# Packing high and rest parts side by side in TensorE, with moved state buffers and earlier level decays

**Profile.** The page is one execution under the profiler, slowest core; times in us unless marked ns, Lnnn a source line. Parts: engine busy times, 40 slices in busy tenths (PEclk is TensorE's granted clock), DMA queues, the critical chain, the costliest instruction groups (busy, mean ns, idle before and its releaser), DMA issues.

```text
span 2207.8 us, 33858 instructions
## 1 busy us (share of the span) xinstructions
PE 2109.7 (96%) x14354; PEld 1843.1 (83%) x14354; DVE 1560.2 (71%) x1794; ACT 1140.1 (52%) x1139; POOL 122.1 (6%) x187
## 2 busy tenths in 40 slices
PE   8899999999999999989899999999999999999995
PEld 8788768889999988878688899788888888888884
DVE  5665846856644356566457666789898998989896
ACT  6464334332443336643323332677777677777773
POOL 1001021000000010001120000000000000000000
PEclk9999999999999999999899999899999999999998
DMA  6334625855344423335426845699999999999991
GB/s 184 97 103 110 199 69 175 275 170 164 107 153 153 136 88 113 112 95 149 157 66 231 266 134 173 249 374 358 358 358 359 357 372 355 361 353 366 362 359 69
DMA packets 291879, 479.43 MB, mean 217 GB/s; under 512 B 18106, under 2 KB 160714, under 8 KB 291720
## 3 DMA queue, kind: packets, MB, share of 16 engines
q1 hardware_dynamic: 280668, 445.45, 59.2%
q0 software_dynamic: 10960, 31.73, 4.2%
q10 hardware_dynamic: 92, 0.00, 0.0%
HBM read 443.81 MB, written 31.23 MB: 215 GB/s over the span
## 4 chain that ended last, share of the span: by engine, by line
PE 81%; DVE 9%; DMA 5%; ACT 3%; issue 2%; POOL 0%; DVEq 0%; ACTq 0%; POOLq 0%; SPq 0%
PE bank L603 12%; PE bank L605 12%; PE bank L604 12%; PE bank L609 11%; PE bank L611 10%; PE bank L610 10%; DVE mixer_rest L1886 1%; PE bank L896 1%; DMA out_c_sample<-arena 1%; DMA weights<-in_w_in 1%; DVE arena L1953 1%; PE bank L1136 1%; DMA out_hgrn_sample<-weights 1%; PE bank L923 1%; DVE weights L2341 1%
## 5 line engine op out<-in xcount | busy, mean ns | idle before, releaser
L2082 DVE TENSOR_TENSOR unit_rest<-weights,unit_high 128x2048 fp32r<-128x2048 f32 x198 | 452.0, 2289 | 62.9 <-ACT unit_high L1491 62.0
L1491 ACT ACTIVATE unit_high<-weights 128x2048 fp32r<-128x2048 f32 x198 | 380.9, 1925 | 122.3 <-PE bank L605 122.3
L1886 DVE TENSOR_TENSOR mixer_rest<-weights,mixer_high 128x2048 fp32r<-128x2048 f32 x90 | 205.4, 2288 | 132.8 <-ACT mixer_high L1348 132.7
L603 PE MATMUL bank<-unit_high,tokens_high 128*128 128x512 f32 (+1 forms) x768 | 290.0, 378 | 0.8 <-DVE tokens_rest L2088 0.8
L604 PE MATMUL bank<-unit_rest,tokens_high 128*128 128x512 f32 (+1 forms) x768 | 285.7, 372 | 0.0
L605 PE MATMUL bank<-unit_high,tokens_rest 128*128 128x512 f32 (+1 forms) x768 | 285.6, 372 | 0.0
L609 PE MATMUL bank<-tokens_in_high,mixer_high 128*128 128x320 f32 x864 | 276.6, 320 | 3.4 <-DVE mixer_rest L1886 1.9
L610 PE MATMUL bank<-tokens_in_rest,mixer_high 128*128 128x320 f32 x864 | 270.3, 313 | 0.0
L611 PE MATMUL bank<-tokens_in_high,mixer_rest 128*128 128x320 f32 x864 | 270.3, 313 | 0.0
L1348 ACT ACTIVATE mixer_high<-weights 128x2048 fp32r<-128x2048 f32 x90 | 171.5, 1909 | 114.1 <-PE bank L611 59.5
L609 PEld LDWEIGHTS bank<-tokens_in_high,mixer_high 128*128 128x128 f32 x864 | 165.6, 192 | 11.4 <-issue 4.0
(11 more groups left out here) (465 smaller groups left out, 4188.6 us busy)
## 6 DMA issues: line engine op xcount, KB each, us to landing
weights<-in_w_in SPq DMA_DIRECT2D x72, 1024.0 KB, 5.6
weights<-in_w_ex_gate SPq DMA_DIRECT2D x67, 1024.0 KB, 7.2
weights<-in_w_ex_up SPq DMA_DIRECT2D x66, 1024.0 KB, 6.9
weights<-in_w_ex_down SPq DMA_DIRECT2D x65, 1024.0 KB, 7.0
arena<-in_w_ex_down SPq DMA_DIRECT2D x23, 1024.0 KB, 7.4
arena<-in_w_ex_up SPq DMA_DIRECT2D x22, 1024.0 KB, 7.2
arena<-in_w_ex_gate SPq DMA_DIRECT2D x21, 1024.0 KB, 7.1
weights<-in_w_ff_gate SPq DMA_DIRECT2D x11, 1024.0 KB, 5.3
```

Source lines behind the costliest of these rows:

```text
L603: nc.tensor.matmul(out, xh, wh, start=start, stop=False)
L1491: nc.scalar.activation(high[n % MOE_SPLIT], raw[n % MOE_RAW], ACT.Copy).then_inc(mo_high, 1)
L1886: nc.vector.tensor_tensor(wl, unit_at(l, *u)[0], wh, ALU.subtract).then_inc(*dv_s.done("unit rest", l, *u))
L2082: nc.vector.tensor_tensor(rest[n % MOE_SPLIT], raw[n % MOE_RAW], high[n % MOE_SPLIT], ALU.subtract)\
```

**Old kernel.**

| what | us |
|---|---|
| median of three runs | 2205.58 |
| the profiled execution's own time | 2209.66 |
| its span | 2207.8 |
| TensorE matmul busy | 2109.7 (96%) |
| TensorE weight load busy | 1843.1 (83%) |
| VectorE busy | 1560.2 (71%) |
| ScalarE busy | 1140.1 (52%) |
| GpSimd busy | 122.1 (6%) |

**Task.**

```python
def token_mixer(x, s_hgrn, c_m, n_m, m_m, conv_buf, w_in, ...):
    z = x @ w_in
    aq, af, ai, ag, bu, bv, bo, big, bfg, ga, gb = jnp.split(z, _split_points(), axis=-1)
    ...
    v_a = ai.astype(f32).reshape(bsz, seq, A_HEADS, A_DV)
    o_a, s_new = hgrn2_scan(q_a, key_a, log_f, v_a, s_hgrn.astype(f32))
    ...
    v_b = bv.astype(f32).reshape(bsz, seq, B_HEADS, B_DH)
    i_pre = big.astype(f32) + b_ig.astype(f32)
    log_fg = jax.nn.log_sigmoid(bfg.astype(f32) + b_fg.astype(f32))
    h_b, c_new, n_new, m_new = mlstm_scan(q_b, k_b, v_b, i_pre, log_fg, c_m.astype(f32), n_m.astype(f32), m_m.astype(f32))
```

**Modification.**

- For the 64 sampled tokens of `v` and `bv`, the high and the rest part of the tokens stand side by side as one stationary operand of 128 columns (`x_both`, built by GpSimd), and two matmuls per piece (weights high, weights rest) replace three. The product holds the high tokens' part on rows 0 to 63 and the rest tokens' part on rows 64 to 127; ScalarE copies the lower rows out and VectorE adds them to the upper (`values`).
- For the gates, the high and rest parts of all eight columns stand side by side (`gates_both`, 16 columns): 16 matmuls per layer fill one bank, ScalarE copies it out, and a small matmul for each gate (`add_parts`) adds the two parts. One projection step moves to between the two.
- The HGRN2 states get other ring slots, one of them new (over part of `vTok`), and another load order. The mLSTM states are loaded and stored in two halves of two heads each.
- ScalarE issues the exponentials of a level one level further ahead.

```diff
@@ -133,7 +133,9 @@
 
     out, w, first, last = [], 0, MIXER.index(("ga", 0, 0)), MIXER.index(("C", DB - 1, 0))
     for n, (name, i, _) in enumerate(MIXER):
-        if n < first:
+        if name == "S":
+            out.append((0, RING + 1, 2, 0)[i])
+        elif n < first:
             out.append(n % RING)
         elif name == "C":
             out.append(RING - 1 + i % 2)
@@ -149,9 +151,9 @@
     for i in range(1, DB):
         at = MIXER.index(("C", i, 0))
         out[at], out[at + 1] = at + 1, at
-    for i in (2, 3):
-        at = MIXER.index(("S", i, 0))
-        out[at], out[at + 1] = at + 1, at
+    at = MIXER.index(("S", 0, 0))
+    out[at:at + 8] = [MIXER.index(u) for u in (("S", 0, 0), ("S", 1, 0), ("bv", 0, 0), ("S", 2, 0), ("bv", 0, 1), ("bv", 1, 0),
+                                               ("S", 3, 0), ("bv", 1, 1))]
     return out
...
@@ -362,8 +364,9 @@
         oAl = rounded("hgrn_out_rest", a_o, KC, T)
         mix_high = [rounded("mixer_high0", 4 * UNIT, UNIT, base=weights_at), rounded("mixer_high1", 5 * UNIT, UNIT, base=weights_at)]
         mix_high = mix_high + [rounded("mixer_high2", a_row + P, UNIT), rounded("mixer_high3", a_kt, UNIT), rounded("mixer_high4", a_att, UNIT)]
-        gwh = rounded("gates_high", a_att, KC, 8)
-        gwl = rounded("gates_rest", a_att + 64, KC, 8)
+        gates_both = rounded("gates_both", a_x + 9792, KC, 16)
+        gwh, gwl = gates_both[:, :, 0:8], gates_both[:, :, 8:16]
+        gate_parts = view(a_row + 2 * T, T, rows=16)
 
...
         vB = view(a_vb, 3, D)
+        x_both = {"v": rounded("sampled_tokens", a_vb, KC, P), "bv": rounded("sampled_tokens_kept", a_att, KC, P)}
+        v_low = {("v", i): vB[0:NS, 2, 0:512] for i in range(2)}
+        v_low |= {("bv", i): view(a_x + 4608, 512, rows=NS) for i in range(2)}
         kTB = view(a_u, 3, D)
...
-        ring = ring + [view(a_row, UNIT)]
+        ring = ring + [view(a_row, UNIT), view(a_v, UNIT)]
...
+        add_parts = view(place(8), 8, rows=16)
...
@@ -716,9 +725,16 @@
                     pe.wait_ge(*dv_s.at("unit rest", l, name, i, part))
                 if part == 0:
                     claim(pe, "G" if t < 2 else "S", l, name, i, 3 + t)
-                out = of(l, name, i, 3 + t)[0:r, :]
+                if t == 2:
+                    pe.wait_ge(*po_s.at("both", l, name))
+                out = of(l, name, i, 3 + t)
                 for j in range(4):
                     k = 4 * part + j
+                    if t == 2:
+                        both = x_both[name][:, k, :]
+                        nc.tensor.matmul(out, both, wh[:, j], start=k == 0, stop=False)
+                        mm = nc.tensor.matmul(out, both, wl[:, j], start=False, stop=k == KC - 1)
+                        continue
                     mm = split_product(out, xh[:, k, t0:t0 + r], xl[:, k, t0:t0 + r], wh[:, j], wl[:, j], k == 0, k == KC - 1)
                 mm.then_inc(*pe_s.done("mm", l, name, i, m))
                 if t == 2:
@@ -777,7 +793,7 @@
 
                 pe.wait_ge(*dv_s.at("att", l, hf))
                 pe.wait_ge(*ac_s.at("cross", l, hf))
-                pe.wait_ge(*ac_s.at("v", l, "v", hf, 5))
+                pe.wait_ge(*dv_s.at("values", l, "v", hf))
...
@@ -869,14 +885,22 @@
                     out = claim(pe, "W", l, "rsB", h)
                     nc.tensor.matmul(out[:, 0:T], sel[:, h, :], rsB, start=True, stop=True).then_inc(*pe_s.done("rsB", l, h))
 
+            def gate_products(l):
+
+                pe.wait_ge(*dv_s.at("gates rest", l))
+                out = claim(pe, "G", l, "gate parts")[0:16, 0:T]
+                for k in range(KC):
+                    nc.tensor.matmul(out, gates_both[:, k, :], xh[:, k, :], start=k == 0, stop=False)
+                    mm = nc.tensor.matmul(out, gates_both[:, k, :], xl[:, k, :], start=False, stop=k == KC - 1)
+                mm.then_inc(*pe_s.done("gate parts", l))
+
             def gates(l):
-                pe.wait_ge(*dv_s.at("gates rest", l))
+
+                pe.wait_ge(*ac_s.at("gate parts", l))
                 for g in range(2):
                     out = claim(pe, "G", l, "gate", g)
-                    for k in range(KC):
-                        mm = turned_product(out[0:HB, 0:T], gwh[:, k, 4 * g:4 * g + 4], gwl[:, k, 4 * g:4 * g + 4],
-                                            xh[:, k, :], xl[:, k, :], k == 0, k == KC - 1)
-                    mm.then_inc(*pe_s.done("gate", l, g))
+                    nc.tensor.matmul(out[0:HB, 0:T], add_parts[:, 4 * g:4 * g + 4], gate_parts, start=True, stop=True)\
+                        .then_inc(*pe_s.done("gate", l, g))
...
@@ -984,6 +1008,7 @@
                     claim(pe, "I", l, "interB")
                 inter = of(l, "interB")
                 w, full, n = unit_at(l, "C", b)
+                pe.wait_ge(c_first[b % 2], 16 * (l * DB // 2 + b // 2 + 1))
                 pe.wait_ge(full, n)
...
@@ -1267,8 +1292,10 @@
                             step()
                 step()
                 step()
+                gate_products(l)
+                step()
                 gates(l)
-                for _ in range(4):
+                for _ in range(3):
                     step()
                 for u in range(DB // 2):
...
@@ -1364,8 +1391,14 @@
                     if m < 3:
                         act.wait_ge(*pe_s.at("mm", l, name, i, m))
                         return
-                    r = TT[m - 3][1]
-                    copy_out(l, (vTok if name == "v" else vB)[0:r, m - 3, 512 * i:512 * i + 512], name, i, m, r, 512)
+                    if m < 5:
+                        copy_out(l, (vTok if name == "v" else vB)[:, m - 3, 512 * i:512 * i + 512], name, i, m, P, 512)
+                        return
+                    act.wait_ge(*pe_s.at("mm", l, name, i, m))
+                    if i == 1:
+                        act.wait_ge(*dv_s.at("values", l, name, 0))
+                    nc.scalar.activation(v_low[name, i], of(l, name, i, m)[NS:P, :], ACT.Copy)\
+                        .then_inc(*ac_s.done("v low", l, name, i))
...
@@ -1626,8 +1659,8 @@
                     decays(l, hf, 1)
                     step()
                     for lv in range(-1, LEVELS):
-                        if 1 <= lv < LEVELS - 1:
-                            decays(l, hf, lv + 1)
+                        if 0 <= lv < LEVELS - 2:
+                            decays(l, hf, lv + 2)
...
@@ -1665,6 +1698,10 @@
                 step()
                 step()
                 act.wait_ge(load["bias"], 48)
+                act.wait_ge(*pe_s.at("gate parts", l))
+                nc.scalar.activation(gate_parts, of(l, "gate parts")[0:16, 0:T], ACT.Copy).then_inc(*free(ac_s, l, "gate parts"))
+                table[("act", "gate parts", l)] = ac_s.count
+                step()
                 for g in range(2):
                     act.wait_ge(*pe_s.at("gate", l, g))
                     nc.scalar.activation(rows[g], of(l, "gate", g)[0:HB, 0:T], ACT.Identity,
@@ -1672,7 +1709,6 @@
                 table[("act", "gates", l)] = ac_s.count
                 act.wait_ge(*dv_s.at("abs f", l))
...
-                step()
...
+                nc.vector.tensor_tensor(add_parts, ident[0:16, 0:8], ident[0:16, 8:16], ALU.add).then_inc(*dv_s.done())
...
@@ -1928,6 +1965,13 @@
                 settle()
                 nc.vector.tensor_scalar(lbc[:, :, 1, :], lbc[:, :, 0, :], -1.0, 1.0, ALU.mult, ALU.add).then_inc(*dv_s.done())
                 settle()
+
+            def values(l, name, i):
+                dve.wait_ge(*ac_s.at("v low", l, name, i))
+                nc.vector.tensor_tensor((vTok if name == "v" else vB)[0:NS, 2, 512 * i:512 * i + 512],
+                                        of(l, name, i, 5)[0:NS, :], v_low[name, i], ALU.add)\
+                    .then_inc(*free(dv_s, l, name, i, 5))
+                table[("dve", "values", l, name, i)] = dv_s.count
...
                         collect(l, hf, lv - 1)
+                        if lv == 4:
+                            values(l, "v", hf)
...
                 for j in range(CW):
+                    if j == 2:
+                        values(l, "bv", 0)
...
+                dve.wait_ge(stored["S1"], 16 * (l + 1))
...
                     .then_inc(*dv_s.done("cvg", l))
                 settle()
+                values(l, "bv", 1)
...
+                        if h == 1:
+                            table[("dve", "newC first", l, b)] = dv_s.count
...
                     nc.gpsimd.memset(t, 0.0).then_inc(*po_s.done("att", l))
+                if l == 0:
+                    pool.wait_ge(*pe_s.at("par"))
+                pool.wait_ge(*dv_s.at("x rest", l, KC - 1))
+                nc.gpsimd.tensor_copy(x_both["v"][:, :, 0:NS], xh[:, :, SEQ:T]).then_inc(*po_s.done())
+                nc.gpsimd.tensor_copy(x_both["v"][:, :, NS:P], xl[:, :, SEQ:T]).then_inc(*po_s.done("both", l, "v"))
...
```

(42 more changed lines are left out.)

**Forecast.** The prediction took TensorE to bound the kernel (busy 96% of the span, 81% of the chain of waits). It summed 2206 - 43 - 19 + 8 to about 2152 us and predicted 2154 us, between 2138 and 2176.

**Effect.** New time over old: 0.974, so faster.

The changed kernel takes 2151.26 us (median of four runs, 2146.56 to 2153.59) against 2206.51 us for the kernel before in the same set of runs: a ratio of 0.974, 95% interval 0.9702 to 0.9778. The profiled execution took 2150.49 us; its span is 2148.7 us against 2207.8.

A forecast was written before the change was run, and what follows sets the result against it.

The forecast's parts named there:

- 43 us for the packing: Token mixers of both layers: 64 sampled-token matmuls fewer at 0.390 us (25 us) and 60 gate matmuls at 0.309 us (18.5 us).
- 19 us for the waits: TensorE's shorter waits in the mixers: 8 us for HGRN2 states, 8 us at the levels, about 3 us for mLSTM states.
- 8 us given back: State stretch of both layers: 4 us per layer added back to the time, because VectorE has little slack there.
- What is taken from TensorE comes off the end, unless another engine is close behind: Token mixers of both layers, first 1,270 us: TensorE time removed there shortens the whole kernel, with that exception.
- the way to end slower that the prediction named: New hand-overs put VectorE's chain and transfers ahead of TensorE in every stage; freed time becomes waits, about 2215 us; chance 0.03.
- The gates' extra hop through ScalarE: At the gates: claimed to be hidden behind a projection step, so no time was charged for it.
- The waits for HGRN2 states: TensorE stands 8.4 us because the last state's load waits for the second's store; 8 us taken as gain.
- The levels wait 21.7 us: TensorE's wait at the levels for VectorE's operands; exponentials one level ahead were to gain 8 us.
- The mLSTM loads in halves: Loads of mLSTM states, split in halves, were to give back about 3 us of TensorE's wait.
- VectorE has 7.1 us of slack in the state stretch: The stretch loses about 10 us of TensorE time per layer, but VectorE's slack is only 7.1 us; 4 us put back.

**Why the time came out where it was predicted, though its terms did not.**

The main cause of the gain is the moves, not the packing. With the moves alone, that is the state slots, the split state transfers and the earlier exponentials, the kernel took 2156.1 us, 52.8 us less than the 2208.89 us before it; with the two packings alone it took 2205.48 us, 3.4 us less, which is within its uncertainty. The whole change takes 2151.26 us against 2206.51. The prediction said 2154 us with the two causes nearly the other way round: 43 us for the packing, 19 us for the waits, 8 us given back. The sum held because two large errors cancelled, and that is luck. The waits were worth far more than 19 us, for more idle time went than was counted, and the prediction had no term for the clock: with the moves alone TensorE's idle time fell by 33.3 us, and the same 14,354 matmuls took 23.3 us less, at a mean granted clock of 0.985 in place of 0.973.

**The packing: 64 matmuls at 0.390 us each and 60 at 0.309 us, 43 us.** This step failed, first by its price: a duration in the rows covers a matmul from start to finish, but the next one starts long before that. In the trace before, 320-column matmuls start 0.147 us apart and 512-column ones 0.23 us. At these prices 64 matmuls are 14.7 us; the gates' 48 matmuls per layer took 7.0 us from the first to the next product behind them (197.92 to 204.95 us), and the packed ones take 2.3 us and 1.3 us for the additions, which saves 3.4 us per layer. So by the starts the packing frees 21.5 us, not 43. The Trainium skill, "Trainium Kernel Development and Optimization", Performance Expectations, calls matmul busy time a bad metric for the distance to roofline because matmuls are pipelined, and the starts here agree. By the Trainium skill, "TensorE: Matmul & The Clock Gate", Back-to-back issue gap, an isolated matmul of N columns at full clock has a gap of N / 2.4 + 2.5 ns, which gives as estimates 136 and 216 ns, and in a stream of weight loads and matmuls 512 columns take about 131 ns; the streams here have 147 and about 230 ns, near the first and far from the second, and these decide.

**What is taken from TensorE comes off the end, unless another engine is close behind.** The step failed here a second time. The prediction made this exception for the state stretch alone (from the first HGRN2 state's matmul to the convolution's transposes); VectorE was close behind among the levels too, so most of the 21.5 us came to nothing. Freed time that turns into waits was also the way to end slower that the prediction named: it came about, but took back most of the packing's gain and no more than that. Among the levels, TensorE waits for VectorE's operands: with the packings alone these waits grew from 21.7 to 26.0 us. With the moves they were down to about 2 us, and with the sampled tokens packed as well they are back at 9, which takes most of the 7.4 us (32 matmuls at 0.23 us) saved there. Among the state updates, VectorE was busy 44.7 of 45.8 us with the moves alone; the packed `bv` products freed TensorE and gave VectorE two more additions (0.68 us each, the second as the stretch ends), and the stretch went from 45.8 to 46.5 us in layer 0 and from 45.9 to 46.2 in layer 1. So the 64 matmuls saved on the sampled tokens bought nothing that shows: the moves with the packed tokens took 2156.98 us, no better than the 2156.1 us of the moves alone. The packed gates do pay, and they stand in TensorE's own run of projections ahead of the states: the moves with the packed gates took 2148.75 us, and the level stretch (from the first projection to the state stretch) went from 190.2 and 189.0 us to 187.5 and 187.4. The gates' extra hop through ScalarE was hidden, as predicted: no wait of TensorE for it stands in the list of the kernel after.

**The waits for HGRN2 states: 8 us.** The mechanism was right: the last load waited for the store of the second state, and waits no more. The size was not: the new slots alone brought 20.6 us. The wait was 8.4 us of idle time, and behind it the clock was at half. In layer 0 before, the granted clock was 1.00 up to the wait, with TensorE busy throughout; from the end of the wait, 257.1 us, to 265.4 us it was 0.50, and then 1.00 again. The first `bv` matmuls after the wait start 0.42 to 0.43 us apart and those 3 us later about 0.24 us:

```profile
263.24 0.63 PE L604 MATMUL bank<-mixer_rest,tokens_in_high 128*128 128x512 f32 x1
263.66 0.63 PE L605 MATMUL bank<-mixer_high,tokens_in_rest 128*128 128x512 f32 x1
264.09 0.63 PE L603 MATMUL bank<-mixer_high,tokens_in_high 128*128 128x512 f32 x1
...
266.05 0.40 PE L605 MATMUL bank<-mixer_high,tokens_in_rest 128*128 128x512 f32 x1
266.29 0.39 PE L603 MATMUL bank<-mixer_high,tokens_in_high 128*128 128x512 f32 x1
```

This view is the timeline (start, duration, engine, line). The two state stretches shrank by 8.4 us of idle time and 9.3 us of busy time at the higher clock, 17.7 us. "TensorE: Matmul & The Clock Gate", Part 1, of the Trainium skill describes these two levels, 1.2 GHz after idling and 2.4 GHz after work, and the trace agrees with its granted clock of 0.50 and 1.00.

**The levels wait 21.7 us, of which 8 were to go.** The term was mis-sized, not the mechanism: the earlier exponentials alone brought 25.4 us. They took away nearly the whole wait (2.2 us are left), and with it 6.5 us that the same matmuls had lost at a lower clock (granted 0.99 and 0.97 in the two stretches, then 1.00). The cut to 8 had no row behind it.

**The mLSTM loads in halves: about 3 us.** By difference of the other runs it is about 7 us, with an uncertainty as large; this was derived and not run. TensorE's wait for these states fell from 8.5 to 1.3 us with the moves alone.

**VectorE has 7.1 us of slack in the state stretch, so 4 us per layer are put back.** The limit held: the slack is gone from the list of VectorE's waits, and its chain now makes up the state stretch. The stretch lost 6.9 us in layer 0 and 9.8 us in layer 1, where the prediction has about 10 - 4 = 6. But the new slots alone had used up the slack (45.8 us, with VectorE busy for 44.7), so what was lost is the whole of what the `bv` packing freed there, 3.7 us per layer.

**What to carry to other kernels.**

Price a removed matmul by the distance between starts in its own stream, never by its duration, and only where the chain of waits of that stretch runs through TensorE; where it ran through VectorE here, the removed matmuls were worth nothing that shows. Price a wait of TensorE by its idle time and by the half-clock matmuls behind it: here the state wait cost about twice what the list of waits showed, and the levels' waits about a third more (6.5 us of busy time behind 19.4 us of idle time). When a prediction's total holds, run the parts alone, since large terms of opposite error can give the right sum.

**What the runs showed of the hardware.**

A packed stationary operand of 128 columns costs no more matmul time than a 64-column one (0.393 to 0.398 us against 0.390, and starts 0.23 us apart with either). Its weight load is longer, 0.188 against 0.133 us, but lies beside the matmul ahead of it. So filling the array was free on TensorE in this stream, and its price lies in the extra copy and addition on the other engines. An idle stretch of 3.5 us ahead of the last HGRN2 state was followed by matmuls at little more than half the issue rate, and the granted clock of the ten microseconds around it read 0.68 and of the next ten 0.81:

```profile
252.00:262.00 10.00, 6.54 (x67) 5.12 (x67) 9.06 (x26) 0.84 (x1) 1.15 (x1) 0.68 0.81 237
262.00:272.00 10.00, 10.00 (x42) 7.40 (x39) 3.69 (x15) 1.20 (x2) 1.15 (x1) 0.81 0.59 184
```

The second of these windows of the kernel before (columns as in the views of stretches above) has TensorE fully busy, so its busy share shows nothing of the loss; only the clock and the starts do.
